# Ten projection units of the second block moved between the rounds of its state-space chunks, and residual rows kept in device memory

## The chip, the cores and the metric

One core of one Trainium2 chip runs the kernel as one launch. The metric is device time in microseconds, the median of several runs. The core's engines, each with an instruction stream of its own that runs in program order, are TensorE (PE, matmuls and transposes; PEld is its weight load), VectorE (DVE), ScalarE (ACT), GpSimd (POOL) and SyncE (SP); SP's and POOL's queues start the DMAs.

## The reference, cut to what matters

Two blocks run one after the other on x (512 tokens x 1024). The first (`first_block`) projects x, runs a convolution branch, a differential attention and a memory attention, and adds their gated sum. The second is the one that the change touches:

```
def second_block(x, c, ...):
    x = layer_norm_2(x, emb_ln_g, emb_ln_b)
    sh1, sc1, gt1, sh2, sc2, gt2 = split(silu(c) @ w_ada + b_ada, 6)
    h = x * (1.0 + sc1) + sh1
    p = h @ w_in                      # 1024 x (512 pu + 512 pv + 1824 rwkv)
    y_a = gmlp_spatial_gating(p[..., :MIX_A], p[..., MIX_A:2 * MIX_A], ...)
    y_b = rwkv7_time_mix(p[..., 2 * MIX_A:], ...)
    mix = concatenate([y_a, y_b]) @ w_out
    x = layer_norm_2(ALPHA * x + gt1 * mix, ln1_g, ln1_b)
    h = x * (1.0 + sc2) + sh2
    gu = h @ w_ffn_in
    f = (silu(gu[..., :2816]) * gu[..., 2816:]) @ w_ffn_out
    return layer_norm_2(ALPHA * x + gt2 * f, ln2_g, ln2_b)

def gmlp_spatial_gating(pu, pv, ln_g, ln_b, w_s, b_s):
    u = gelu(pu)
    v = layer_norm_2(gelu(pv), ln_g, ln_b)     # in 4 chunks of 128 tokens
    s = einsum('gts,bnsgd->bntgd', w_s * tril, v) + b_s
    return u * s

def rwkv7_time_mix(p, mu, ...):
    p = p + (token_shift(p) - p) * mu          # r, k, v: 512 each; wd 64, ad 64, gd 160
    decay = exp(-exp(-softplus(-(w0 + tanh(wd) @ w_up)) - 0.5))
    a = sigmoid(a0 + ad @ a_up);  g = sigmoid(gd) @ g_up
    kk = k * k_k, made unit length per head;  k = k * (1 + (a - 1) * k_a)
    state scan over the 512 tokens, 8 heads of 64 x 64:
        S = S * decay + (S @ -kk) (kk * a)^T + v k^T;  y = S @ r
    y = group_norm(y) + (sum(r * k * r_k)) * v
    return y * g
```

## The kernel before, in words

Every engine's program is written out by hand; semaphores join the programs, and each engine runs its own in order. Matmuls of fp32 data are made of three products: `mm3` (L642 to L645) multiplies hi by hi, lo by hi and hi by lo parts, so each projection needs its weights split. SP loads raw weights, 512 KB for one **unit**, into a ring of four; ACT copies the hi part (`feed_hi`, L691), DVE subtracts it for the lo part (`feed_lo`, L699), into a ring of three. The **units** of w_in_2 are: pu 0 to 3 (128 features each), pv (512 features, by token, as four units' worth of work), and rwkv 0 to 14 (0 to 3 r, 4 to 7 k, 8 to 11 v, 12 wd and ad, 13 and 14 gd). `feature_unit` is 24 matmuls (eight steps of `mm3`) of 128 x 512 into one PSUM bank, of which `units` has three. An rwkv unit is evicted by ACT times (1 - mu) (the "own token") and then DVE adds mu times the bank shifted by a token (`dve.wait_ge(*shift_done ...)`, L2390).

The order around the change is this. `pe_second_in` runs pu 0 and 1 (split early, while the first block ends), pu 2 and 3, pv, and then the fifteen rwkv units in SHIFT_ORDER, i = 0 to 14. Beside them DVE and ACT normalise the pv token tiles one for each i = 0 to 3 (`dve_spatial`: statistics L2416 and L2423, root on ACT, three passes, copy to `v_sg_hi` on ACT, remainder `v_sg_lo`), PE multiplies them by the spatial weights (`mm3` of 128 x 128) behind units 2 to 5, DVE adds the bias and multiplies by `u_T` (the gelu of pu, kept in SBUF), and ACT and DVE split the product y_a, i = 3 to 7. Features are 128 columns of r, k, v; `features(f)` for f = 0 to 3 is decay, inverse decay and the scaled copies that the chunk algorithm needs (PE two lora matmuls and a matmul of squares, some 20 passes of DVE and ACT, in seven steps), `tokens(f)` transposes four of them by PE, copied by ACT. HEAD_STEPS says how many steps of features(0), features(1), tokens(0), tokens(1) an engine takes after unit i.

After them come the rounds, where `chunks(f)` solves 64-token triangular systems (masks on DVE, copies on ACT, 64 x 64 matmuls L1366 to L1495 on PE) and `states(f)` passes on the state. `interleave` takes a step of each generator in turn, the same on every engine:

```
interleave(chunks(0), chunks(1), itertools.chain(features(2), features(3)))
interleave(itertools.chain(tokens(2), tokens(3)), chunks(2), chunks(3), states(0), states(1))
interleave(states(2), states(3), out_steps())
```

`out_steps` starts the output projection w_out_2 with y_a, waiting for the last `ya_lo`. Its result is added to the rows `x_rows` (512 x 1024 fp32 in SBUF, four tiles), followed by the row norm and the feed-forward part.

Of the kernel before, what the change touches and what calls it, by code (L numbers as in the profile page):

```python
# [8 lines left out]
FP32 = mybir.dt.float32  # L9
# [74 lines left out]
def unit_plan():  # L84
# [59 lines left out]
    for n in range(4):  # L144
        f(("pu", n), "w_in_2", n * P)
    t(("pv", 0), "w_in_2", MIX)
    for n in SHIFT_ORDER:
        f(("rwkv", n), "w_in_2", 2 * MIX + n * P)
# [21 lines left out]
EARLY = (("pu", 0), ("pu", 1), ("ffn_g", 0), ("ffn_u", 0))  # L170
# [118 lines left out]
def build(nc, dram, out):  # L289
# [118 lines left out]
    u_T = here("u_T", [P, FW, S])  # L408
# [9 lines left out]
    here = Map(nc, Y_AT + OFFSET, H_AT)  # L418
    y_a = here.pair("y_a", [P, FW, S])
# [4 lines left out]
    here, there = Map(nc, B_AT, M_AT), Map(nc, loose_at, END)  # L424
    work, tokens = [], []
    for n in range(2):
        LM0, LM1 = there(f"LM{n}a", [P, 2, TT, 3 * CHUNK]), here(f"LM{n}k", [P, 2, TT, 2 * CHUNK])
# [3 lines left out]
    state_at = there.at  # L431
    chunk_state = [(here(f"P_T{n}", [P, NC, CHUNK]), here(f"Z{n}", [P, NC, CHUNK])) for n in range(2)]
    there = Map(nc, state_at, END)
    f_sq, f_a, f_kk = ([scratch[n], None, scratch[n], None] for n in (2, 1, 6))
    f_sq[1], f_a[1], f_kk[1] = (there(f"f_{c}1", [P, S]) for c in ("sq", "a", "kk"))
    f_sq[3], f_a[3], f_kk[3] = scratch[7], here("f_a3", [P, S]), here("f_kk3", [P, S])
    here = Map(nc, H_AT, B_AT)
    y_b = here("y_b", [P, FW, 2, S], FP32R)
    here, there = Map(nc, Y_AT, H_AT), Map(nc, B_AT, M_AT)
    early_parts = {label: (here if n < 2 else there).pair(f"early_weight{n}", [P, UNIT]) for n, label in enumerate(EARLY)}  # L440
# [3 lines left out]
    sums_at, sums = here.at, {name: here.pair(f"sum_{name}", [P, KT // 2, M]) for name in ("S2", "S3", "S1", "S4")}  # L444
    sums_end = here.at
# [4 lines left out]
    ln_rows = [here(f"ln_rows{n}", [P, S]) for n in range(2)]  # L450
    hidden_at = []
# [30 lines left out]
    feature_places = bank_ring((4, 5, 6, 7))  # L482
# [4 lines left out]
    wide = bank_ring((0, 1, 2, 4, 5, 6, 7))  # L487
# [20 lines left out]
    sg_ring = place_ring((0, 1, 2, 3))  # L508
# [445 lines left out]
    def unit_bank(pe, label):  # L954
        return units.take(pe, label, taken[TAKEN_BY[label[0]]], *label)
# [392 lines left out]
    def pe_tokens(pe, f):  # L1348
# [3 lines left out]
        for n, (source, step) in enumerate(((AR[:, f, 0, :], "A"), (f_kk[f][:, :], "be"), (f_a[f][:, :], "ke"), (v_T[:, f, :], None))):  # L1352
# [8 lines left out]
            if n % 2:  # L1361
                yield
# [1988 lines left out]
```

## Time and profile before

| what | value |
|---|---|
| median of three runs | 1575.47 us (1568.75 to 1576.17) |
| profiled execution | 1572.88 us |
| its span on the core | 1570.8 us |
| PE busy in the span | 1518.1 us, 97% |
| DVE, ACT, POOL busy | 1093.5, 749.5, 191.9 us |

All rows are of the one profiled execution; times in the trace count from the start of its span. A busy PE is not PE at its peak, since ends of pipelined matmuls are modelled.

### The profile page before, as it was taken

The page shows a single profiled execution, that of the slowest core. Times are in us where ns is not written, and L with a number is a line of the kernel's source. Part 1 is how long each engine was busy: PE and PEld are TensorE (multiplying, and loading weights), DVE is VectorE, ACT ScalarE, POOL GpSimd, SP SyncE. Part 2 cuts the span into 40 slices and gives each one's busy share as a digit, 9 for nine tenths or more (in the row PEclk, how much of TensorE's full clock was granted, in tenths as well). Part 3 has the DMA queues.
Part 4 walks back from the last instruction along what each step waited for, and adds up shares of the span by engine and source line. Part 5 has one row for each costly group of instructions (what it writes and reads, how often), then busy time and mean ns, then how long its engine had stood idle before and what let it go on. Part 6 is the DMA issues. An engine that isn't in the chain of part 4 may idle for free.

```text
span 1570.8 us, 25892 instructions
## 1 busy us (share of the span) xinstructions
PE 1518.1 (97%) x10408; PEld 1252.6 (80%) x10408; DVE 1093.5 (70%) x1898; ACT 749.5 (48%) x1253; POOL 191.9 (12%) x159
## 2 busy tenths in 40 slices
PE   7999999999999999999999999988898999999998
PEld 6878786888888877777788888767767899989886
DVE  5999994666655478758544747886547978867556
ACT  5544455535522477747632625654424544444223
POOL 2435364500010000000004000000000000000000
PEclk9999999999999999999999999999999999999999
DMA  6323243454465323232424232210002233433331
GB/s 220 94 86 120 90 147 108 160 165 146 147 184 182 116 86 95 90 111 81 147 95 142 74 121 81 81 43 4 3 29 86 90 108 106 123 97 121 101 98 54
DMA packets 45798, 166.18 MB, mean 106 GB/s; under 512 B 5280, under 2 KB 5408, under 8 KB 45680
## 3 DMA queue, kind: packets, MB, share of 16 engines
q1 hardware_dynamic: 43056, 155.95, 30.8%
q0 software_dynamic: 2624, 8.59, 1.9%
q8 instruction: 83, 1.36, 0.4%
q14 instruction: 35, 0.29, 0.1%
HBM read 162.42 MB, written 2.10 MB: 105 GB/s over the span
## 4 chain that ended last, share of the span: by engine, by line
PE 79%; DVE 15%; ACT 3%; issue 2%; DMA 0%; SPq 0%; DVEq 0%; ACTq 0%
PE bank L643 24%; PE bank L645 24%; PE bank L644 23%; DVE bank L2390 7%; PE bank L1366 1%; PE bank L1218 1%; ACT scratch L654 1%; DVE small L2416 1%; DVE x_rows L2390 1%; PE bank L1197 1%; DVE scratch L2387 0%; DVE weight_lo L699 0%; PE bank L1463 0%; ACT weight_hi L691 0%; DMA x_in<-in_x 0%
## 5 line engine op out<-in xcount | busy, mean ns | idle before, releaser
L691 ACT ACTIVATE weight_hi<-raw 128x1024 fp32r<-128x1024 f32 x195 | 205.8, 1057 | 384.6 <-PE bank L645 381.1
L643 PE MATMUL bank<-h_T_hi,weight_hi 128*128 128x512 f32 (+1 forms) x848 | 342.0, 403 | 2.8 <-DVE conv_in L2387 2.1
L699 DVE TENSOR_TENSOR weight_lo<-raw,weight_hi 128x1024 fp32r<-128x1024 f32 x138 | 168.8, 1224 | 238.6 <-ACT weight_hi L691 238.6
L645 PE MATMUL bank<-h_T_hi,weight_lo 128*128 128x512 f32 (+1 forms) x848 | 329.8, 389 | 0.0
L644 PE MATMUL bank<-h_T_lo,weight_hi 128*128 128x512 f32 (+1 forms) x848 | 329.2, 388 | 0.0
L643 PEld LDWEIGHTS bank<-h_T_hi,weight_hi 128*128 128x128 f32 x848 | 160.1, 189 | 43.2 <-issue 8.5
L2390 DVE SCALAR_TENSOR_TENSOR bank<-conv_in,columns,bank 128x512 f32<-128x512 f32 x240 | 181.4, 756 | 8.3
L644 PEld LDWEIGHTS bank<-h_T_lo,weight_hi 128*128 128x128 f32 x848 | 160.3, 189 | 33.5 <-issue 3.6
L645 PEld LDWEIGHTS bank<-h_T_hi,weight_lo 128*128 128x128 f32 x848 | 159.8, 188 | 33.8
L699 POOL TENSOR_TENSOR weight_lo<-raw,weight_hi 128x1024 fp32r<-128x1024 f32 x57 | 141.8, 2488 | 154.1 <-ACT weight_hi L691 154.1
L643 PE MATMUL bank<-h_T_hi,half_weight_hi 128*128 128x256 f32 (+1 forms) x240 | 79.1, 330 | 0.0
L644 PE MATMUL bank<-h_T_lo,half_weight_hi 128*128 128x256 f32 (+1 forms) x240 | 79.1, 330 | 0.0
L645 PE MATMUL bank<-h_T_hi,half_weight_lo 128*128 128x256 f32 (+1 forms) x240 | 79.1, 330 | 0.0
L643 PE MATMUL bank<-branch_hi,weight_hi 128*128 128x512 f32 x192 | 75.8, 395 | 0.1
L645 PE MATMUL bank<-branch_hi,weight_lo 128*128 128x512 f32 x192 | 74.8, 389 | 0.0
L644 PE MATMUL bank<-branch_lo,weight_hi 128*128 128x512 f32 x192 | 74.7, 389 | 0.0
L643 PE MATMUL bank<-weight_hi,hidden_hi 128*128 128x512 f32 x176 | 68.5, 389 | 0.0
L644 PE MATMUL bank<-weight_lo,hidden_hi 128*128 128x512 f32 x176 | 68.5, 389 | 0.0
L645 PE MATMUL bank<-weight_hi,hidden_rest 128*128 128x512 f32 x176 | 68.5, 389 | 0.0
L643 PE MATMUL bank<-weight_hi,h_T_hi 128*128 128x512 f32 x160 | 62.5, 390 | 0.0
L645 PE MATMUL bank<-weight_hi,h_T_lo 128*128 128x512 f32 x160 | 62.3, 389 | 0.0
L644 PE MATMUL bank<-weight_lo,h_T_hi 128*128 128x512 f32 x160 | 62.3, 389 | 0.0
(500 smaller groups left out, 3193.0 us busy)
## 6 DMA issues: line engine op xcount, KB each, us to landing
raw<-in_weights SPq DMA_DIRECT2D x289, 512.0 KB, 3.5
x_in<-in_x SPq DMA_DIRECT2D x4, 512.0 KB, 5.8
x_rows<-in_x POOLq DMA_DIRECT2D x4, 512.0 KB, 4.9
out<-x_rows SPq DMA_DIRECT2D x3, 512.0 KB, 2.6
mem_in<-in_mem POOLq DMA_DIRECT2D x2, 512.0 KB, 4.2
ln_rows<-in_ln_g POOLq DMA_DIRECT2D x4, 256.0 KB, 4.4
ln_rows<-in_ln_b POOLq DMA_DIRECT2D x4, 256.0 KB, 5.1
silu_row<-in_c POOLq DMA_DIRECT2D x1, 512.0 KB, 6.6
```

The source lines that it names most:

```text
L643: pe.matmul(o, lhs[0], rhs[0], start=start, stop=False, skip_group_check=onto)
L644: pe.matmul(o, lhs[0], rhs[1], start=False, stop=False, skip_group_check=onto)
L645: return pe.matmul(o, lhs[1], rhs[0], start=False, stop=stop, skip_group_check=onto)
L654: return act.activation(o, i, func, bias=bias, scale=scale)
L691: act.activation(weight_parts(u)[0][:, :], raw[u % RAW][:, :], ACT.Copy).then_inc(*weight_hi.up(u))
L699: engine.tensor_tensor(lo[:, :], raw[u % RAW][:, :], view(hi[:, :]), ALU.subtract).then_inc(*ready.up(u))
L1197: done = pe.transpose(bank[:, cut(j)], s_ring["s", h, t, 0][:, cut(j)], ident[:, :])
L1218: pe.matmul(bank, ones_head[:, :], norm_ring_d[what, h], start=True, stop=True).then_inc(*norm_sum.up(what, h))
L1366: return pe.matmul(bank[lanes, cut(m, CHUNK)], lhs(m, rows), rhs(m, rows), start=True, stop=True)
L2390: return dve.scalar_tensor_tensor(out=o, in0=a, scalar=scalar, in1=b, op0=op0, op1=op1)
L2416: dve.bn_stats(found[:, 6 * n:6 * n + 6], source[:, cut(n, 512)]).then_inc(*dve_own.up())
```

## The change

Of w_in_2's units two rwkv units (12 and 4) take the early places of pu 0 and 1, seven rwkv units (HEAD_UNITS) stay in front of the rounds, and ten go into them as fills: six rwkv units (ROUND_UNITS) in the first round, and pu 0 to 3 in the second. A fill gives one `mm3`, three matmuls, after each step of chunks or features. As pu comes last, the spatial product is kept in `y_full`, the gelu of pu is taken in its PSUM bank, multiplied into `y_full`, and split into `y_a` at the end of the second round; `u_T` is gone. HEAD_STEPS takes features(0) already at i = 0, and PE takes the same steps as DVE and ACT. To make room in SBUF the four tiles of `x_rows` are written to device memory (`x_kept`) once the head's row work is done, and read back by POOL's queue after the ZY matmuls of f = 2 and 3; DVE's residual waits for them. Two banks are for fills, six for the other matmuls of the rounds (seven before). The transposes of tokens go 0, 3, 1, 2. Cut to its core:

```
-SHIFT_ORDER = (12, 13, 14, 0, 4, 1, 5, 8, 9, 2, 6, 10, 3, 7, 11)
+FIRST_UNITS = (12, 4)
+HEAD_UNITS = (0, 8, 5, 1, 9, 6, 2)
+ROUND_UNITS = (7, 3, 10, 11, 13, 14)
-HEAD_STEPS = {6: 1, 7: 3, 8: 2, 9: 2, 10: 2, 11: 2, 12: 2, 13: 2, 14: 2}
-PE_HEAD_STEPS = HEAD_STEPS | {10: 0, 11: 4}
+HEAD_STEPS = {0: 1, 1: 1, 2: 2, 3: 3, 4: 3, 5: 3, 6: 5}
...
+    for t in range(TT):
+        pool.dma_start(dram["x_kept"][cut(t), :], x_rows[t][:, :]).then_inc(*spilled[t].up())
+    for f in (2, 3):
+        pool.wait_ge(*pe_c.at(f, "ZY", 1))
+    for t in range(TT):
+        pool.wait_ge(*spilled[t].at())
+        pool.dma_start(x_rows[t][:, :], dram["x_kept"][cut(t), :]).then_inc(*reloaded[t].up())
...
+    def pe_fill(pe, labels, freed):
+        for label in labels:
+            hi, lo = parts[turn_of[index[label]] % SPLIT]
+            bank = fill_places.take(pe, label, freed, label[1])
+            pe.wait_ge(*lo_ready(index[label]))
+            for k in range(KT):
+                done = mm3(pe, bank, ..., k == 0, k == KT - 1)
+                if k == KT - 1:
+                    done.then_inc(*product.up(*label))
+                yield
...
-        interleave(chunks(0), chunks(1), itertools.chain(features(2), features(3)))
-        interleave(itertools.chain(tokens(2), tokens(3)), chunks(2), chunks(3), states(0), states(1))
+        interleave(chunks(0), fills[0], chunks(1), fills[0], itertools.chain(features(2), features(3)), fills[0])
+        interleave(itertools.chain(tokens(2), tokens(3)), chunks(2), fills[1], chunks(3), fills[1], states(0), states(1))
...
-        pe.wait_ge(*ya_lo.at(TT - 1))
+        pe.wait_ge(*ya_lo.at(FW - 1))
...
+    def act_fill_gates(act):
+        def gelu(n):
+            feed_hi(act)
+            act.wait_ge(*product.at("pu", n))
+            activate(act, fill_places["pu", n], fill_places["pu", n], ACT.Gelu_apprx_tanh).then_inc(*u_gelu.up(n))
+        for n in range(FW):
+            for k in range(KT):
+                if n and k == 0:
+                    gelu(n - 1)
+                yield
+        gelu(FW - 1)
+        yield
+        for n in range(FW):
+            act.wait_ge(*u_gated.at(n))
+            act.activation(y_a[0][:, n, :], y_full[:, n, :], ACT.Copy).then_inc(*ya_hi.up(n))
...
+    def dve_fill_round(dve):
+        for i, n in enumerate(ROUND_UNITS):
+            for k in range(KT):
+                if i and k == 1:
+                    feed_lo(dve)
+                    dve_shift(dve, ROUND_UNITS[i - 1], fill_places)
+                yield
```

Where the order of instructions changes is shown at three places. The first is DVE's first iterations of the head. Before, a weight split (L699), the shift of a unit (L2390) and the spatial work of token tile 0 (`scratch_68`) are followed at once by the next split:

```order
L699 TENSOR_TENSOR weight_lo<-raw_52,weight_hi 128x1024
L2390 SCALAR_TENSOR_TENSOR lora_in<-bank,columns,lora_in 128x511
L2416 BN_STATS small<-scratch_68 128x6
L2423 BN_AGGR small<-small 128x2
L2427 TENSOR_SCALAR scratch_68<-scratch_68,small 128x512
L2387 TENSOR_TENSOR scratch_68<-scratch_68,rows_157 128x512
L2908 TENSOR_TENSOR scratch_68<-scratch_68,rows_158 128x512
L2395 TENSOR_TENSOR v_sg_lo<-scratch_68,v_sg_hi 128x512
L699 TENSOR_TENSOR weight_lo<-raw_49,weight_hi 128x1024
```

Of the change, the same tile is `v_tile_165`, and the decay pass of features(0) (L3025 to L3029, on `scratch_68` and `scratch_73`) stands between it and the next split:

```order
L2471 TENSOR_TENSOR v_sg_lo<-v_tile_165,v_sg_hi 128x512
L3025 TENSOR_SCALAR scratch_68<-scratch_68 128x512
L3027 SCALAR_TENSOR_TENSOR scratch_73<-keep,scratch_68 128x512
L3029 TENSOR_TENSOR scratch_68<-scratch_73,scratch_68 128x512
L708 TENSOR_TENSOR weight_lo<-raw_51,weight_hi 128x1024
L2466 SCALAR_TENSOR_TENSOR v_T<-bank,columns,v_T 128x511
L2492 BN_STATS small<-v_tile_166 128x6
L2499 BN_AGGR small<-small 128x2
```

The features of f = 0 and 1 thus move up, from behind the spatial tiles to between them, with fewer units beside them. The second place is PE at the start of the rounds, where `Bw_149` and `Bw_150` are the operands of chunks(0) and chunks(1). Before:

```order
L1359 MATMUL bank<-ident,v_T 128x128 x4
L1417 MATMUL bank<-AR,Bw_149 64x128 x16
L1417 MATMUL bank<-AR,Bw_150 64x128 x16
L1334 MATMUL bank<-lora_in,lora_w 128x512
L1336 MATMUL bank<-lora_in,lora_w 128x512
L1366 MATMUL bank<-ident,LM0a 64x64 x16
L1366 MATMUL bank<-ident,LM1a 64x64 x16
```

Of the change, from the same step of chunks(0) on:

```order
L1457 MATMUL bank<-AR,Bw_149 64x128 x16
L652 MATMUL bank<-h_T_hi,weight_hi 128x512
L653 MATMUL bank<-h_T_lo,weight_hi 128x512
L654 MATMUL bank<-h_T_hi,weight_lo 128x512
L1457 MATMUL bank<-AR,Bw_150 64x128 x16
L652 MATMUL bank<-h_T_hi,weight_hi 128x512
L653 MATMUL bank<-h_T_lo,weight_hi 128x512
L654 MATMUL bank<-h_T_hi,weight_lo 128x512
L1374 MATMUL bank<-lora_in,lora_w 128x512
L1376 MATMUL bank<-lora_in,lora_w 128x512
```

Three matmuls of a projection unit now stand between any two steps. The third place is ACT at the end of the second round, where Z and k_T are copied for the states. Before:

```order
L2240 ACTIVATE Z_187<-bank 128x4x64 x2
L2243 ACTIVATE k_T<-bank 128x4x64 x2
L691 ACTIVATE weight_hi<-raw_51 128x1024
L2254 ACTIVATE scratch_72<-k_T 128x512
L2254 ACTIVATE scratch_73<-k_T 128x512
```

Of the change, with the gelu in the bank (L663) and the split of y_a (L2232):

```order
L2315 ACTIVATE Z_196<-bank 128x4x64 x2
L2318 ACTIVATE k_T<-bank 128x4x64 x2
L700 ACTIVATE weight_hi<-raw_50 128x1024
L663 ACTIVATE bank<-bank 128x512
L2232 ACTIVATE y_a_hi<-y_full 128x512 x4
L700 ACTIVATE weight_hi<-raw_51 128x1024
L2329 ACTIVATE scratch_72<-k_T 128x512
```

The last gelu and the hi parts of y_a stand behind these copies, and PE's first step of w_out_2 waits for what DVE makes of them.

## Rows read from the trace of the kernel before

**Rows 1.** The page: busy time, share, instructions; the chain by engine.

```profile
PE 1518.1 (97%) x10408; PEld 1252.6 (80%) x10408; DVE 1093.5 (70%) x1898; ACT 749.5 (48%) x1253; POOL 191.9 (12%) x159
...
PE 79%; DVE 15%; ACT 3%; issue 2%; DMA 0%; SPq 0%; DVEq 0%; ACTq 0%
```

**Rows 2.** Windows: busy time of each engine, granted clock, DMA.

```profile
core 0: us, PE busy (x) PEld busy (x) DVE busy (x) ACT busy (x) POOL busy (x), PEclk, DMA share, GB/s
901.30:1031.60 130.30, 129.98 (x602) 105.20 (x601) 89.88 (x128) 65.09 (x97) 1.65 (x3) 1.00 0.31 98
1031.60:1148.80 117.20, 97.50 (x3240) 84.13 (x3241) 75.43 (x137) 53.68 (x100) 0.00 (x0) 0.99 0.03 8
934.00:964.00 30.00, 30.00 (x145) 25.20 (x144) 17.95 (x26) 13.89 (x23) 0.00 (x0) 1.00 0.22 71
964.00:1000.00 36.00, 36.00 (x166) 28.10 (x165) 29.48 (x45) 22.02 (x32) 0.00 (x0) 1.00 0.28 89
1000.00:1031.60 31.60, 31.28 (x148) 24.85 (x147) 24.87 (x36) 21.52 (x32) 0.00 (x0) 1.00 0.26 83
```

**Rows 3.** Waits of PE, 1031.6 to 1148.8 us: total, times, longest.

```profile
PE bank L1366 <- DVE V L2387: 4.0, 2, 2.4
PE bank L1366 <- ACT AL L2224: 3.8, 3, 2.0
```

**Rows 4.** Timeline of DVE: start, duration, operation, idle time before it.

```profile
940.82 1.23 DVE L699 TENSOR_TENSOR weight_lo<-raw,weight_hi 128x1024 fp32r<-128x1024 f32 x1 [4.21 <-ACT weight_hi L691]
...
949.12 1.23 DVE L699 TENSOR_TENSOR weight_lo<-raw,weight_hi 128x1024 fp32r<-128x1024 f32 x1 [0.26 <-ACT weight_hi L691]
...
963.15 1.23 DVE L699 TENSOR_TENSOR weight_lo<-raw,weight_hi 128x1024 fp32r<-128x1024 f32 x1 [0.26 <-ACT weight_hi L691]
...
970.54 0.69 DVE L2387 TENSOR_TENSOR scratch<-scratch,u_T 128x512 f32<-128x512 f32 x1
971.15 1.22 DVE L699 TENSOR_TENSOR weight_lo<-raw,weight_hi 128x1024 fp32r<-128x1024 f32 x1
972.29 0.74 DVE L2390 SCALAR_TENSOR_TENSOR k_T<-bank,columns,k_T 128x511 f32<-128x511 f32 x1
```

**Rows 5.** Timeline of PE: a unit's first and last matmul, the first chunk matmul.

```profile
1022.71 0.48 PE L643 MATMUL bank<-h_T_hi,weight_hi 128*128 128x512 f32 x1
...
1028.02 0.39 PE L645 MATMUL bank<-h_T_hi,weight_lo 128*128 128x512 f32 x1
...
1031.62 1.10 PE L1417 MATMUL bank<-AR,Bw 64*64 64x128 f32 x32 [0.21 <-DVE v_T L2390]
```

**Rows 6.** Timeline of ACT: a table load, an exponential, a weight copy, last k_T copies.

```profile
943.54 1.28 ACT L649 ACT_TABLE_LOAD   x1 [2.18 <-DVE small L2423]
...
1001.23 0.63 ACT L654 ACTIVATE scratch<-scratch 128x512 f32<-128x512 f32 x1 [2.09 <-DVE scratch L2956]
...
1028.50 1.06 ACT L691 ACTIVATE weight_hi<-raw 128x1024 fp32r<-128x1024 f32 x1 [0.27 <-PE bank L645]
...
1147.85 0.67 ACT L2243 ACTIVATE k_T<-bank 128x256 f32<-128x256 f32 x2
```

**Rows 7.** Timeline of DVE: features(0) and features(1), first and last rows.

```profile
985.08 0.42 DVE L2918 TENSOR_SCALAR scratch<-scratch 128x512 f32<-128x512 f32 x1
...
1002.85 1.23 DVE L699 TENSOR_TENSOR weight_lo<-raw,weight_hi 128x1024 fp32r<-128x1024 f32 x1 [1.65 <-ACT weight_hi L691]
...
1004.65 1.28 DVE L2387 TENSOR_TENSOR scratch<-scratch,scratch 128x512 f32<-128x512 f32 x2
...
1026.01 1.22 DVE L699 TENSOR_TENSOR weight_lo<-raw,weight_hi 128x1024 fp32r<-128x1024 f32 x1
```

**Rows 8.** Windows in the second round; the clock is the third from the right.

```profile
1109.70:1112.60 2.90, 1.07 (x37) 0.99 (x34) 0.44 (x1) 0.68 (x2) 0.00 (x0) 1.00 0.00 0
1112.60:1116.00 3.40, 3.40 (x77) 3.35 (x72) 1.50 (x3) 0.00 (x0) 0.00 (x0) 0.52 0.02 5
```

**Rows 9.** Timeline of PE: the first matmul of the output projection.

```profile
1149.21 0.50 PE L643 MATMUL bank<-weight_hi,y_a_hi 128*128 128x512 f32 x1
```

**Rows 10.** DMA issues: operation, times, KB each, median us to landing.

```profile
x_rows<-in_x POOLq DMA_DIRECT2D x4, 512.0 KB, 4.9
```

More of the change, by code:

```diff
@@ L417, in build @@
     h2_T = here.pair("h2_T", [P, KT, S])
-    here = Map(nc, Y_AT + OFFSET, H_AT)
-    y_a = here.pair("y_a", [P, FW, S])
+    here = Map(nc, Y_AT, H_AT)
+    y_full = here("y_full", [P, FW, S])
+    key_masks_at = here.at
+    v_tiles = [here(f"v_tile{n}", [P, S]) for n in range(TT)]
     here = Map(nc, H_AT, B_AT)
@@ L450, in build @@
     ln_rows = [here(f"ln_rows{n}", [P, S]) for n in range(2)]
+    early_parts |= {label: place.pair(f"early_weight{n}", [P, UNIT]) for n, (label, place) in enumerate(zip(EARLY[2:], (here, last_sum)), 2)}
     hidden_at = []
@@ L954, in unit_bank @@
     def unit_bank(pe, label):
+        if label[0] == "rwkv":
+            return units.take(pe, label, shift_done, label[1])
         return units.take(pe, label, taken[TAKEN_BY[label[0]]], *label)
@@ L2141, in act_second_in @@
         head = head_features(lambda f: act_features(act, f), lambda f: act_tokens(act, f))
[L2142 removed]
+        for i, n in enumerate(HEAD_UNITS):
             feed_hi(act)
[L2144 to L2146 removed]
+            act_own_token(act, n, units)
             if i < TT:
@@ L2871, in dve_second_in @@
         dve.wait_ge(*rows_loaded.at("emb", 1, 1))
-        for n in range(4):
-            if n >= 2:
-                feed_lo(dve)
+        for n in range(2):
             for half in range(2):
                 dve_gain_rows(dve, "emb", n, half, rows).then_inc(*moved.up("emb", n, half))
-        feed_lo(dve, KT // 2)
+        for n in FIRST_UNITS:
+            dve_shift(dve, n, units)
+        feed_lo(dve)
+        for n in range(2, 4):
+            for half in range(2):
+                dve_gain_rows(dve, "emb", n, half, rows).then_inc(*moved.up("emb", n, half))
@@ L2896, in dve_second_in, with dve_shift @@
-            head_steps(head, i)
+            head_steps(head, i)
+    def dve_shift(dve, n, banks):
+        o, p = shift_target(n), banks["rwkv", n]
+        dve.wait_ge(*shift_own.at(n))
+        fused(dve, o[:, 1:S], p[:, 0:S - 1], column("mu_shift_2", n), o[:, 1:S], ALU.mult, ALU.add).then_inc(*shift_done.up(n))
+    def dve_fill_round(dve):
+        for i, n in enumerate(ROUND_UNITS):
+            for k in range(KT):
+                if i and k == 1:
+                    feed_lo(dve)
+                    dve_shift(dve, ROUND_UNITS[i - 1], fill_places)
+                yield
+        feed_lo(dve)
+        dve_shift(dve, ROUND_UNITS[-1], fill_places)
+        yield
@@ new lines, in dve_fill_gates, with gated @@
+    def dve_fill_gates(dve):
+        def gated(n):
+            feed_lo(dve)
+            dve.wait_ge(*sg_out.at(TT - 1))
+            dve.wait_ge(*u_gelu.at(n))
+            mult(dve, y_full[:, n, :], y_full[:, n, :], fill_places["pu", n]).then_inc(*u_gated.up(n))
+        for n in range(FW):
+            for k in range(KT):
+                if n and k == 1:
+                    gated(n - 1)
+                yield
+        gated(FW - 1)
+        yield
+        yield
+        for n in range(FW):
+            dve_rest(dve, y_a[1][:, n, :], y_full[:, n, :], y_a[0][:, n, :], ya_hi.at(n)).then_inc(*ya_lo.up(n))
+        yield
```

164 lines of the change are left out of this document (92 added, 72 removed).

## The prediction

> **What bounds the kernel now.** I first read the page's busy times and its chain: TensorE (PE) is busy 97% of the span, and the chain that ended last is 79% PE and 15% VectorE (DVE) [rows 1]. The change touches one region, so the rest of the working is about that region, and I read it with the windows [rows 2]. From 901.3 to 1031.6 us stands the **head**: the projection units of the second block, with the spatial gating and features(0), features(1) on the side. PE is busy 129.98 of its 130.3 us, so the head is bound by PE. From 1031.6 to 1148.8 us stand the **rounds**. There PE is busy 97.5 of 117.2 us and idle 19.7 us. The waits of the rounds name what it waits for: small matmuls that need a DVE or ScalarE (ACT) result of the chain just before, the longest 2.4 us [rows 3].
>
> So the change has an obvious gain, 19.7 us of idle PE to fill. The question is what the head does when its PE work is taken away. DVE's timeline tells that [rows 4]. Between the weight splits at 940.82, 949.12 and 963.15 lie 8.3 us and then two iterations of 7.0 us each, and the split at 949.12 was not held up by PE: it waited 0.26 us, whereas the split at 940.82, like those ahead of it, waited 4.21 us where PE paced it. From 949 us on, DVE and ACT hand one token tile back and forth (statistics on DVE, root on ACT, three passes on DVE, copy on ACT, remainder on DVE) in the order of the program, and one iteration takes 7.0 us of which DVE works about 60% (17.95 of 30 us) [rows 2]. I call this in-order pair **the lane**. In the kernel before, PE has enough units queued to be busy beside it.
>
> **The change part by part.**
>
> *PE work moved.* A unit is 24 matmuls; its first starts at 1022.71 us, its last at 1028.02 [rows 5], so one start each 0.23 us and 5.44 us for the unit. Ten units leave the head: 54.4 us. They come back in the rounds, in pieces of three matmuls. The instruction count of PE does not change.
>
> *What the head then takes.* Units 2 and 3 of pu stood ahead of the pv unit. Without them the lane starts its first iteration 2 x 5.44 = 10.9 us sooner: the split of 940.82 comes at 929.9 us. From there I add up the lane by rows.
> - Four spatial iterations: 8.3 + 7.0 + 7.0, and for the last 963.15 to 971.15 (the start of the next split, 8.0 us) less two gating passes of 0.69 us [rows 4], 6.6 us. Together 28.9 us. Features(0) now lies between them and changes ACT's table, so one more table load of 1.28 us [rows 6] is paid: 30.2 us. One pass that writes y_full, 0.7 us like the pass at 970.54, makes 30.9 us.
> - Features(0), before: from 985.08 us [rows 7] to the end of ACT's last exponential at 1001.23 + 0.63 = 1001.86 us [rows 6], 16.8 us, less two units' split and shift (2 x (1.23 + 0.74) = 3.9) [rows 4] and one remainder (0.7), plus the two closing products, 1.28 us [rows 7]: 13.4 us. Its waits for ACT stay in that sum, since the engines run in order.
> - Features(1), before: from the split at 1002.85 us to the split at 1026.01 us, 23.2 us [rows 7], less four splits and shifts (7.9) and the products of features(0) (1.28): 14.0 us. The three units of i = 4 to 6 add 5.9 us again, three y_full passes 2.1 us.
> - Tokens(0) and tokens(1), transposed on PE and copied on ACT: 3 to 5 us after the last product. From the split that follows features(1), at 1026.01 us, to the first chunk matmul at 1031.62 us the kernel before takes 5.6 us [rows 5, 7], with a unit's matmuls in between, so I take 4 us.
>
> Sum: 929.9 + 30.9 + 13.4 + 14.0 + 5.9 + 2.1 + 4 = about 1000 us. PE, which has only seven units (38 us) and four spatial tiles left for these 70 us, must wait in it for the squares of features(0) and features(1), since its kk matmuls stand behind the second and the fifth unit and nothing behind them may pass. PE's waits here are long, so its clock matters. In the rows a gap of 2 us in round 2 (1109.7 to 1112.6) is followed by 3.4 us at a granted clock of 0.52, which is the 1.2 GHz level [rows 8]. The 77 small matmuls of that stretch would take 2.3 us at the mean of the rounds (97.5 us for 3240), so such a fall costs 1.1 us. It comes once more here, after the longest wait; being inside the head it is covered there unless it reaches into the rounds, where I count it. Because a lane walked leaves out semaphores I add 2 us: rounds begin at about 1002 us, not 1031.6. **The head gives back 29.6 of the 54.4 us taken out of it.** Bounds: if every wait in the lane stays and ACT's extra sigmoids (two table loads) are in line, 1008 us (23.6 us back); if the waits partly vanish, 998 us (33.6 us).
>
> *What the rounds take up.* Added: 54.4 us of PE. Beside it DVE gets ten splits of 1.23 us, six shifts of 0.74 us and eight gating and remainder passes of 0.69 us, some 22 us on top of 75.4; ACT gets ten copies of 1.06 us, ten evictions of 0.6 us and two or three table loads, some 23 us on top of 53.7. Both stay below the time that the rounds will take (some 155 us), so PE bounds them. The most that can be hidden is the idle 19.7 us. Some of it stays: the first and last steps of a round have no fill beside them that is free to run, and a fill of 0.68 us cannot cover a wait of 2.4 us. I take 16 us, with bounds 10 (the fills cover only their own 0.68 us at some 15 waits) and 20. Rounds: 117.2 + 54.4 - 16 = 155.6 us.
>
> A second measure of this room is a rule of the page "Perfetto Trace Analysis", section "Identifying the Most-Contended Engine", of the Trainium skill: judge TensorE by the busy share of its weight loads, not of its matmuls. By the rows that share is 84.13 of 117.2 us = 0.72 in the rounds and 105.2 of 130.3 = 0.81 in the head, so the rule would leave 117.2 x (1 - 0.72/0.81) = 13 us to fill instead of 19.7, and the sum would be 3 us worse.
>
> *The end of round 2.* The output projection now needs the gated remainder of unit pu 3, whose fill is the last. Behind the last k_T copy ACT copies a weight (1.06), takes the gelu (about 0.6, as other passes over 512 columns) and writes four y_a_hi tiles (0.6 each), and DVE writes the last remainder (0.7): 4.7 us [rows 6]. Before, the first projection matmul starts at 1149.21 us [rows 9], 0.7 us after the last k_T copy ends at 1147.85 + 0.67. The difference is 4.0 us if the last fill ends with the chain's last matmul, and about 2.5 us if it ends earlier and the gelu overtakes the copies. **+3.2 us.**
>
> *Spill and reload.* Four 512 KB transfers each way from POOL's queue, landing in 4.9 us each [rows 10]. The DMA share is 0.03 in the rounds [rows 2]. The reload starts when the last ZY matmuls are done and is needed at the first residual, one whole output half later (four token tiles, over 20 us of PE at 0.23 us a matmul). I cost it at nothing. DVE's residual now waits for it, and behind that wait stand the row sums and the whole feed-forward part, so if the cover were gone it would cost up to 4 x 4.9 us = 20 us. Bounds 0 to 5. The early pair of units (rwkv 12 and 4 in the place of pu 0 and 1), the order of the token transposes and the ring of six banks move no work between engines in these stretches: nothing, with the PE work of the other units as cover.
>
> **Sum** against the profiled execution, 1572.9 us (its span is 1570.8; the median of the three runs, 1575.5, is 0.2% higher): +54.4 - 29.6 - 16 + 3.2 = +12.0, and +1.1 for one more stretch at the low clock: **about 1586 us**. With the bounds of the head (23.6 to 33.6), of the rounds (10 to 20) and of the end, this case alone reaches from 1576 to 1600.
>
> **Rivals.**
> 1. *The rounds swallow more than the idle time* (faster). PE's 97.5 busy us in the rounds are 3240 small matmuls with a weight load each; if a 512-column matmul between them lets those loads and the pipeline's ends run underneath, the floor is the weight loads, 84.1 us, and 33 us may be hidden, not 16. With a head that gives 33 us back: 54.4 - 33 - 33 + 3 = -9, **1564 us**. For it: the busy time of pipelined matmuls is modelled. Against: the same weight loads also bound the big units. It decides if the rounds last less than 140 us. The Trainium skill ("Perfetto Trace Analysis", section "Optimization Strategy") says interleaving regimes with different most-contended engines may help; these rows show a head bound by PE and rounds bound partly by waits, which is that condition.
> 2. *Only the idle time, but all of it* (no change). The head gives 31 us, the rounds 20, the end costs 1: +4 us, **1577 us**. For it: PE's waits in the rounds are short and many.
> 3. *Fills and chains take turns* (much slower). A unit's split, eviction and shift (1.2 + 1.1 us on ACT and DVE, then 0.7) stand in the same in-order queues as the chains' masks and copies, so each fill delays the chain by about what it covers, and nothing is hidden: 54.4 - 29.6 - 0 + 3.2 + 1.1 = +29, **1602 us**. For it: the waits of the rounds are for DVE and ACT [rows 3]. Against: both are under two thirds busy there [rows 2]. It decides if the rounds last over 167 us.
> 4. *The DVE lane is shorter than I walk it* (faster). DVE's busy time in 934 to 1031.6 us is 17.95 + 29.48 + 24.87 = 72.3 us [rows 2]; less eight units' split and shift (15.8) and the gating (4.9), 51.6 us. Without a single wait the rounds would begin at 983 us, and the sum would be -6, **1567 us**. Against: each wait in it is a hand-over between two engines that run in order.
>
> **How the numbers follow.** Forecast 0.50, rival 1 0.13, rival 2 0.22, rival 3 0.09, rival 4 0.06. What lies within 0.5% of the median (1567.6 to 1583.3 us) is about what a measurement of this kernel can't tell from no change. Faster: rivals 1 and 4, 0.19. Same: rival 2 and a sixth of the forecast, 0.30. Slower: the rest of it and rival 3, 0.51. The range that holds eight in ten leaves out half of rival 3 and most of rival 1: 1565 to 1601 us; the forecast's own is 1576 to 1600.
>
> **What would show it.** Right: the first chunk matmul starts at about 100 us after the head's begin (29 to 30 us sooner than before), PE shows two waits of 5 to 16 us for the squares in the head, DVE's iterations there are 9 to 11 us long, the rounds last 150 to 160 us with under 6 us of PE idle, and the output projection starts 5 to 6 us after the last fill. Wrong: rounds that begin before 990 us or last under 140 us (faster), or rounds over 165 us with PE idle beside fills (rival 3), or a residual that waits for its reload.

## The result, and the profile after

The changed kernel takes 1611.17 us (median of four runs, 1609.59 to 1613.71) against 1575.82 us: 1.0236 times as long, 95% interval 1.0202 to 1.027. Forecast were 1586 us, with a range up to 1601: the direction was right and the size a third of what came. The profiled execution of the change took 1613.71 us, 40.8 us more than the 1572.88 us of before.

The page's busy times and its chain, the counterparts of [rows 1], hardly tell the two apart: PE is busy 96% instead of 97%, the chain is PE again.

```profile
PE 1549.0 (96%) x10408; PEld 1260.2 (78%) x10408; DVE 1094.0 (68%) x1898; ACT 757.1 (47%) x1258; POOL 195.5 (12%) x167
...
PE 79%; DVE 15%; ACT 4%; issue 2%; DMA 0%; DVEq 0%; SPq 0%; ACTq 0%
```

PE's busy time grew by 31 us although it runs the same 10408 instructions. The windows (columns as in [rows 2]) of the head, of the rounds and of the first stretch behind them say where:

```profile
901.30:1010.74 109.44, 86.02 (x364) 66.43 (x362) 69.93 (x104) 47.62 (x71) 3.75 (x7) 0.84 0.28 93
1010.74:1183.36 172.62, 166.75 (x3490) 125.14 (x3489) 96.00 (x162) 78.20 (x129) 2.13 (x4) 0.99 0.12 40
1183.36:1222.50 39.14, 38.87 (x217) 26.77 (x218) 16.09 (x37) 10.93 (x15) 0.00 (x0) 0.94 0.20 66
```

The same windows of the kernel before, with its rounds cut at the first chunk matmul and the first matmul of the output projection:

```profile
1031.62:1149.21 117.59, 97.89 (x3248) 84.43 (x3248) 75.42 (x138) 53.66 (x100) 0.00 (x0) 0.99 0.03 8
1149.21:1185.85 36.64, 36.64 (x220) 25.56 (x218) 16.14 (x37) 9.94 (x14) 0.00 (x0) 1.00 0.15 44
```

Three differences make the 40.8 us:

| stretch | forecast | measured | apart |
|---|---|---|---|
| head, to the first chunk matmul (1031.62, now 1010.74) | -29.6 | -20.9 | +8.7 |
| rounds, to the first matmul of w_out_2 (117.6, now 172.6) | +41.6 | +55.0 | +13.4 |
| behind it (421.6 to the span's end, now 428.4) | +1.1 | +6.8 | +5.7 |

The rounds hold 54.4 us more units and got 55.0 us longer, so against the kernel before the interleaving gained nothing net. Yet PE's waits there did go. These are the waits of PE from the head to the end of the rounds, in the form of [rows 3]:

```profile
PE bank L1380 <- ACT f_sq L2246: 9.3, 1, 9.3
PE bank L652 <- DVE y_a_lo L2471: 5.2, 1, 5.2
PE bank L1380 <- ACT scratch L2246: 5.1, 1, 5.1
PE bank L652 <- DVE y_full L2965: 3.7, 1, 3.7
PE bank L1399 <- ACT AL L2285: 3.2, 1, 3.2
PE bank L1391 <- DVE v_T L2463: 2.1, 1, 2.1
```

Inside the rounds nothing is left but the 5.2 us for the last y_a; the other large ones are the head's. Of 19.7 us of idle PE 0.7 remain besides. But PE's busy time in the rounds is 166.75 us, where 97.89 + 54.4 = 152.3 were to be expected: 14.5 us more for the same matmuls, at the same mean clock of 0.99. PE's timeline shows where a matmul of a fill costs more than in a unit, where starts are 0.23 us apart [rows 5]:

```profile
1015.99 0.39 PE L653 MATMUL bank<-h_T_lo,weight_hi 128*128 128x512 f32 x1
1016.22 0.40 PE L654 MATMUL bank<-h_T_hi,weight_lo 128*128 128x512 f32 x1
1016.54 1.15 PE L1406 MATMUL bank<-ident,LM0a 64*64 64x64 f32 x32
1017.62 0.50 PE L652 MATMUL bank<-h_T_hi,weight_hi 128*128 128x512 f32 x1
1017.96 0.39 PE L653 MATMUL bank<-h_T_lo,weight_hi 128*128 128x512 f32 x1
1018.19 0.40 PE L654 MATMUL bank<-h_T_hi,weight_lo 128*128 128x512 f32 x1
1018.51 0.27 PE L1406 MATMUL bank<-ident,LM1a 64*64 64x64 f32 x2
```

The first chunk matmul (tile 64*64) starts 0.32 us after the last matmul of a fill (tile 128*128), and the second matmul of a fill 0.34 us after the first. The profile names no wait here. This is what the experiments take apart first.

### The profile page after: what moved, and what is told of

It is laid out like the page before. It is cut to its first block, busy times and chain, and to the rows that moved or that the text cites. A ratio compares the mean times of both kernels' runs of the same rounds, so it can differ in the third digit from the quotient of the medians.

```text
span 1611.8 us, 25908 instructions
## 1 busy us (share of the span) xinstructions
PE 1549.0 (96%) x10408; PEld 1260.2 (78%) x10408; DVE 1094.0 (68%) x1898; ACT 757.1 (47%) x1258; POOL 195.5 (12%) x167
## 4 chain that ended last, share of the span: by engine, by line
PE 79%; DVE 15%; ACT 4%; issue 2%; DMA 0%; DVEq 0%; SPq 0%; ACTq 0%
PE bank L652 24%; PE bank L654 22%; PE bank L653 22%; DVE bank L2466 7%; PE bank L1406 3%; DVE weight_lo L708 1%; ACT weight_hi L700 1%; PE bank L1236 1%; DVE small L2492 1%; ACT scratch L663 1%; DVE x_rows L2466 1%; PE bank L1215 1%; PE bank L1503 0%; DVE scratch L2463 0%; DVE scratch L2466 0%
## 5 line engine op out<-in xcount | busy, mean ns | idle before, releaser
L652 PE MATMUL bank<-h_T_hi,weight_hi 128*128 128x512 f32 (+1 forms) x848 | 351.1, 414 | 3.2 <-DVE conv_in L2463 2.1
```

The costliest lines, as they stand in the source:

```text
L652: pe.matmul(o, lhs[0], rhs[0], start=start, stop=False, skip_group_check=onto)
```

## The experiments

Two theories for the rounds: (A) each passage between 64x64 tiles and full 128x128 matmuls costs PE time, so many small fills are dear; (B) the passages are free, and waits or the clock make the rounds long. Two for the head: (L) DVE and ACT set its length and PE only follows; (P) PE's own waits set it. Each kernel was timed beside the kernel before, which had medians of 1571.6 to 1573.1 us there.

**Larger fills.** `fill6` gives two steps at every second place and `fill12` four at every fourth (shown):

```
             for k in range(KT):
-                done = mm3(pe, bank, ..., k == 0, k == KT - 1)
+                for j in range(k, k + 4) if k % 4 == 0 else ():
+                    done = mm3(pe, bank, ..., j == 0, j == KT - 1)
```

> The change with fills of two steps (six matmuls) instead of one (three), each at every second place. Theory A (a fill costs about 0.3 us beyond its matmuls, because PE passes from 64x64 tiles to 128x128 matmuls and back): in the rounds 62 separate fills become about 35, so about 8 us are saved, 1603 us, and PE still has almost no wait in the rounds. Theory B (fills are free, the rounds are long because PE is handed results late or because its clock is low after the head's waits): the larger fills delay the chains more, 1611 us or above.

> The change with fills of four steps (twelve matmuls, 2.7 us) at every fourth place. Theory A: about 20 separate fills instead of 62, 12 us saved at the borders, some 3 us of waits of the chains come back: 1602 us. Theory B: longer than the change, 1613 us or above, since the chain steps between two fills wait uncovered.

Measured: 1604.04 us (ratio to before 1.0197, interval 1.0176 to 1.0219) and 1600.79 us (1.0181, 1.0154 to 1.0209), against 1.0236 of the change. By their times the two are not apart from each other; the windows of the traces tell them apart. The windows of the rounds, first of `fill6`, then of `fill12`:

```profile
1006.11:1174.11 168.00, 159.76 (x3489) 125.46 (x3488) 95.84 (x162) 77.83 (x129) 2.13 (x4) 1.00 0.13 41
```

```profile
1009.51:1174.38 164.87, 154.97 (x3489) 126.54 (x3488) 96.20 (x162) 77.93 (x129) 2.13 (x4) 1.00 0.14 41
```

In the three traces the 240 fill matmuls stand in 65, 39 and 20 separate groups, and PE is busy 166.75, 159.76 and 154.97 us in the rounds: 7.0 us for 26 groups and 4.8 us for 19, so 0.27 and 0.25 us a group, each time. PE's idle time grows from 5.9 to 8.2 and 9.9 us as the groups get fewer. The clock is 0.99, 1.00 and 1.00 in the three, so it is not the clock. That is theory A, and B, by which larger fills had to be slower, falls. (That the rounds of `fill6` begin 4.6 us sooner than those of the change is not the fills' doing: its head is the same, but began 3.5 us sooner in that execution; more on that under `head11`.)

**The border by itself.** `bench` puts matmuls whose results are not read ahead of the rounds of the change:

```
+        for _ in range(16):
+            tiles(32)           # 64x64 tiles
+            wide_ones(3)        # 128x512
+        tiles(16 * 32)
+        wide_ones(16 * 3)
+        (the same with narrow(16), 128x64 with 128x128 weights, for tiles(32))
```

> The change with extra matmuls ahead of the rounds, whose results nobody reads: 16 times (32 of 64x64 tiles, then 3 of 128x512), then the same 512 and 48 in two blocks, then 16 times (16 of 128x64 with full 128x128 weights, then 3 of 128x512), and these in two blocks. Theory A: the alternating tiles take about 16 x 0.3 = 5 us longer than the blocks, and the alternating full-size ones under 1 us longer. Theory B: no difference in either pair (under 1 us).

Measured in one execution, the alternating tiles and then the two blocks, by windows of this kernel:

```profile
1014.42:1060.88 46.46, 46.46 (x1074) 38.87 (x1073) 0.00 (x0) 0.00 (x0) 0.00 (x0) 1.00 0.01 3
1060.88:1102.10 41.22, 41.22 (x1076) 39.26 (x1075) 0.00 (x0) 0.00 (x0) 0.00 (x0) 1.00 0.01 3
```

The same matmuls take 46.46 us in turn and 41.0 us in blocks (the next stretch begins at 1101.90): 5.4 us for 16 turns, 0.34 us each, with no other engine at work and the clock at 2.4 GHz throughout. Of the second pair the blocks can't be compared whole, as the clock fell in the narrow one (more on that at the end), but its start can, where the clock was still 1.00. A turn of the alternating part, and the first 16 matmuls of the narrow block:

```profile
1101.90 1.87 PE L1615 MATMUL bank<-h_T_hi 128*128 128x64 f32 x16
1103.61 0.94 PE L1619 MATMUL bank<-h_T_hi 128*128 128x512 f32 x3
1104.39 0.30 PE L1615 MATMUL bank<-h_T_hi 128*128 128x64 f32 x2
...
1141.59 1.87 PE L1615 MATMUL bank<-h_T_hi 128*128 128x64 f32 x16
```

A turn takes 39.69 / 16 = 2.48 us (its window stands at the end). In the blocks the narrow matmuls start 0.112 us apart, before the clock falls, and the wide ones 0.227 us apart at a clock of 1.00, so 16 and three of them take 1.79 + 0.68 = 2.47 us: the same. Between narrow and wide matmuls that both use full-size weights, a passage costs nothing that these rows show; it is the passage between 64x64 tiles and full-size ones that costs. The page "TensorEngine Tiling (Array Packing)" of the Trainium skill, section "Key Properties", says that changing the tiling mode drains TensorE; it gives no figure. The two pairs of `bench` agree with it, and the runs put the price at 0.25 to 0.34 us for a passage there and back.

**No interleaving.** `nofill` runs the ten units as a block between the head and the rounds:

```
+        for fill in fills:
+            interleave(fill)
-        interleave(chunks(0), fills[0], chunks(1), fills[0], itertools.chain(features(2), features(3)), fills[0])
+        interleave(chunks(0), chunks(1), itertools.chain(features(2), features(3)))
```

> The change, but the ten units run as a block between the head and the rounds, nothing between the chunk steps. If the interleaving gains about as much as its borders cost (theory A), the time is that of the change less the wait for the last y_a and less the slow clock behind it, 4 to 6 us: 1605 to 1608 us, with the rounds at 117 us as in the kernel before and 20 us of PE idle in them. If the interleaving hides the idle time and the loss is elsewhere (theory B), the 20 us of idle time come on top: 1625 us or more.

Measured: 1612.98 us (1.0248, 1.0223 to 1.0274), which by its interval can't be told from the change. The block takes 55.0 us (the first chunk matmul moves from 1010.74 to 1065.72) and the rounds 120.9, together 175.9 against 172.6 of the change. So by the traces interleaving in pieces of three gains 3 us over not interleaving at all.

```profile
1065.72:1186.59 120.87, 98.84 (x3249) 84.70 (x3249) 79.30 (x143) 56.70 (x104) 1.64 (x4) 0.97 0.03 9
```

The expected 4 to 6 us at the end did not come: these rounds are 3.3 us longer than those before, with one gap of 5.1 us between starts at their first identity step (PE waits 4.5 us there for a mask of DVE) and a mean clock of 0.97. B's 1625 us is refuted.

**The head.** `kklate` leaves DVE's and ACT's programs alone and gives PE its own steps, which put the matmuls of the squares one unit later:

```
+PE_HEAD_STEPS = {0: 1, 2: 1, 3: 5, 4: 1, 5: 5, 6: 5}
...
-            head_steps(head, i)
+            head_steps(head, i, PE_HEAD_STEPS)
```

> The change with PE's matmuls of the squares one unit later in the head (behind the third and the sixth unit instead of the second and the fifth); DVE, ACT and all else unchanged. Theory L (the hand-overs of DVE and ACT set the head's length, PE only follows): PE waits less at the squares and more behind them, the rounds start within 3 us of the change (1010.7 us), time 1608 to 1612 us. Theory P (PE's own waits and the low clock behind them set it): the first two waits of 5 and 10 us are filled with a unit each, the rounds start 8 us sooner or more, 1603 us or less.

Measured: 1602.61 us (1.0186, 1.0155 to 1.0217). The rounds begin at 1004.62 us instead of 1010.74, 6.1 us sooner, between the marks of L and of P, and last 172.4 us, as in the change.

```profile
1004.62:1176.97 172.35, 166.66 (x3490) 125.15 (x3489) 95.97 (x162) 78.24 (x129) 2.13 (x4) 0.99 0.12 39
```

PE still waits 19 us in this head, but elsewhere, and DVE no longer waits for it where it did. Rows of ACT and of DVE in the change show PE's lateness on its way: ACT's copy of the second token tile waits for PE's spatial matmuls of the first, and DVE's remainder waits for ACT; later ACT's weight copy waits for a unit of PE, and DVE's split for ACT. First ACT, then DVE:

```profile
951.02 0.63 ACT L2193 ACTIVATE v_sg_hi<-v_tile 128x512 fp32r<-128x512 f32 x1 [4.51 <-PE bank L654]
...
990.42 1.06 ACT L700 ACTIVATE weight_hi<-raw 128x1024 fp32r<-128x1024 f32 x1 [4.87 <-PE bank L654]
```

```profile
951.69 0.69 DVE L2471 TENSOR_TENSOR v_sg_lo<-v_tile,v_sg_hi 128x512 fp32r<-128x512 f32 x1 [3.14 <-ACT v_sg_hi L2193]
...
991.52 1.23 DVE L708 TENSOR_TENSOR weight_lo<-raw,weight_hi 128x1024 fp32r<-128x1024 f32 x1 [3.85 <-ACT weight_hi L700]
```

The same two instructions of DVE in `kklate`:

```profile
949.67 0.69 DVE L2472 TENSOR_TENSOR v_sg_lo<-v_tile,v_sg_hi 128x512 fp32r<-128x512 f32 x1 [0.76 <-ACT v_sg_hi L2194]
...
985.56 1.22 DVE L709 TENSOR_TENSOR weight_lo<-raw,weight_hi 128x1024 fp32r<-128x1024 f32 x1
```

So PE's lateness comes to 2.4 + 3.9 = 6.3 us, about what the rounds begin sooner. (DVE also waits 0.9 us for the squares in the change and not in `kklate`, but there its next wait, for ACT, is longer by as much: 2.6 us for 1.7.) PE is late in the change because it stood before the squares, and then ran slowly; windows of the change around its two long waits, with the clock third from the right:

```profile
935.35:940.83 5.48, 0.39 (x3) 0.03 (x1) 3.24 (x5) 3.93 (x6) 0.00 (x0) 0.81 0.00 0
940.83:944.50 3.67, 3.67 (x7) 2.25 (x8) 3.60 (x6) 1.38 (x2) 0.00 (x0) 0.50 0.20 18
...
970.80:981.15 10.35, 1.03 (x4) 0.03 (x1) 8.32 (x14) 6.62 (x11) 0.00 (x0) 0.50 0.15 49
981.15:985.50 4.35, 4.35 (x8) 2.79 (x9) 1.84 (x3) 3.10 (x4) 0.00 (x0) 0.50 0.02 7
```

After each wait the next matmuls run at 1.2 GHz, 0.43 us apart instead of 0.23. So P holds for 6.3 of the 8.7 us that the forecast had missed in the head. The rest of the head is set by the hand-overs between DVE and ACT, as L says: they bound it as long as PE is not late for them.

**More units in the head.** `head11` leaves 7, 3, 10 and 11 there:

```
-HEAD_UNITS = (0, 8, 5, 1, 9, 6, 2)
-ROUND_UNITS = (7, 3, 10, 11, 13, 14)
-HEAD_STEPS = {0: 1, 1: 1, 2: 2, 3: 3, 4: 3, 5: 3, 6: 5}
+HEAD_UNITS = (0, 8, 5, 1, 9, 6, 2, 7, 3, 10, 11)
+ROUND_UNITS = (13, 14)
+HEAD_STEPS = {0: 1, 1: 1, 2: 2, 3: 2, 4: 2, 5: 2, 6: 2, 7: 2, 8: 1, 9: 1, 10: 2}
```

> The change with four more rwkv units in the head (7, 3, 10, 11, with the steps of the features spread over eleven units) and only two (13 and 14) as fills of the first round; pu stays in the second. Theory L: each unit adds its split and shift, 2 us, to the head and fills PE's waits there, so the rounds start at about 1019 us; they lose 21.8 us of units and 8 us of borders and get back 5 to 8 us of idle time, 150 us: about 1596 us. Theory P: the head grows by the four units' 21.8 us, about 1610 us.

> As the one before, with fills of four steps (twelve matmuls). By the borders (0.35 us each): some 30 of its 48 fills merge away, 8 us less and 3 us of waits back: about 1591 us. If borders cost nothing: 1596 us or more.

> As the one before, with the four pu units and 13 and 14 as fills of the first round and none in the second, so that y_a is split early in the second round. The wait for the last y_a (4 to 5 us) and the slow clock behind it (2 us) should go, while the 8 us of idle time of the second round come back in part: 1588 us if the first round takes up six units as it did in the change, 1594 us if it doesn't.

Measured: `head11` 1596.8 us (1.0154, 1.013 to 1.0178), `head11_f12` 1594.42 us (1.0139, 1.0114 to 1.0164), `head11_ya` 1590.95 us (1.012, 1.0099 to 1.014). In `head11` the rounds begin at 1011.79 us, 1 us later than in the change, but its head also began sooner in that execution. The first 128x512 matmul of the head, in the change and in `head11`:

```profile
901.57 0.40 PE L652 MATMUL bank<-weight_hi,h_T_hi 128*128 128x512 f32 x1
```

```profile
897.96 0.40 PE L652 MATMUL bank<-weight_hi,h_T_hi 128*128 128x512 f32 x1
```

From there to the first chunk matmul the head takes 109.2 us in the change and 113.8 in `head11` (113.3 and 113.2 in the other two): four units, 21.8 us of PE, cost the head 4 to 5 us. So PE was idle there for most of what these units take, which is L, and of the 8 us of extra splits and shifts that I had added about half came. In the change, `fill12`, `kklate` and `both`, whose heads are compared above, the head begins within 0.7 us of the same time. The rounds last 156.1 (150 expected; PE is idle for 14 us of them, and the mean clock is 0.96), 152.3 and 147.9 us in the three. The larger fills gain 3.9 us in the rounds where 5 net were expected. Moving the split of y_a away from the end removes its wait (no wait of PE over 2.5 us is left in the rounds) and gains 4.3 us there.

**Both repairs.** `both` is `fill12` and `kklate` in one.

> The change with both repairs, fills of four steps and PE's squares one unit later in the head. If the borders in the rounds and PE's lateness in the head are two separate losses, their gains add: fills of four steps gave 10 us and the later squares 8 to 9 us of 1611 us, so about 1592 us, the rounds start at about 1004 us and last about 165 us. If they are one loss seen twice (a low clock carried from the head into the rounds), the sum is no better than the better of the two: 1601 us.

Measured: 1596.69 us (1.0159, 1.0138 to 1.0179). By the trace the two add up: the rounds begin at 1003.93 us and last 164.3 us, so the first matmul of w_out_2 comes 15.1 us sooner than in the change; `fill12` alone gave 9.0 there and `kklate` 6.4. By the medians it is 14.5 against 10.4 + 8.6, the difference being about what the stretch behind the rounds varies by from one execution to the next (below).

**A version meant to beat the kernel before.** `placed` keeps 17 units in front (eleven rwkv units in the list, pu 0 to 3 behind them, the early two), features(0) behind the spatial tiles, and gives only 13 and 14 as fills:

```
+HEAD_UNITS = [("rwkv", n) for n in (0, 8, 5, 1, 9, 6, 2)] + [("pu", n) for n in range(4)] + [("rwkv", n) for n in (7, 3, 10, 11)]
+ROUND_UNITS = (13, 14)
+SLOTS = {2: 2, 8: 3, 11: 4, 20: 3, 35: 4}      # place in the round: steps
+HEAD_STEPS = {4: 2, 5: 2, 6: 3, 11: 3, 12: 3, 13: 3, 14: 2}
+PE_HEAD_STEPS = {4: 1, 5: 1, 6: 5, 11: 1, 12: 2, 13: 4, 14: 4}
```

> Built on the change: the head keeps eleven rwkv units and then pu 0 to 3 (17 units with the early ones and pv's work apart), features(0) behind the spatial tiles, PE's squares late; only 13 and 14 are fills, all in the first round, as five groups of 2, 3, 4, 3 and 4 steps in front of the steps ahead of which PE waited in the kernel before (after chunk steps 0, 2, 3, 6 and 11). By the borders and the lane: a head bound by PE that is 10.9 us shorter than before (rounds start at about 1021 us), 10.9 us of units in the rounds less 8 to 9 us of covered waits plus 1.8 us of borders (about 121 us), y_a split in the second round with no wait behind it: 1566 us, 8 us under the kernel before. If spill, reload, the six-bank ring or the table loads of the four gelus cost more than seen so far: 1575 us or more.

> As the one before, but the sixteen steps stand one by one behind the first sixteen steps of the round. By the borders (0.35 us each, 16 instead of 5: 4 us) and waits that three matmuls cover only in part (some 3 us): 5 to 7 us longer than the one before, 1572 us. If only the amount of work moved counts: the same time.

> As the two before, but the sixteen steps stand together behind the first chunk step, where they cover nearly nothing: the covered waits (8 to 9 us) come back, the borders are saved: 7 to 8 us longer than the first, 1573 us, about the kernel before.

Measured: 1587.47 us (1.0094, 1.0078 to 1.0111), 1586.46 us (1.009, 1.0074 to 1.0106) and 1592.23 us (1.013, 1.0115 to 1.0145). None beats the kernel before, and the first expectation missed by 21 us. The rounds begin at 1030 us, not 1021, and last 133.3 us, not 121. The head is 2.9 us shorter than before, where 10.9 were expected; why was not tried. PE is idle 21.9 us in the rounds, more than in the kernel before, and the waits of PE in the rounds of `placed` are for the same chain results, only longer:

```profile
PE bank L1404 <- DVE V L2449: 4.4, 2, 3.3
PE bank L1514 <- ACT AL L2293: 3.9, 1, 3.9
PE bank L1404 <- DVE LM1a L2449: 2.9, 1, 2.9
```

So with few fills a fill in front of a wait did not remove it: a unit's weight copy and eviction now stand on ACT and DVE in the same place. That these are what lengthens the waits is read from the order and was not tried. Another cause stands untested beside it, the clock. The heads and the rounds of `placed`, and then of `placed_none`, whose mean clock in the rounds is 0.96 and 0.93, where the kernel before had 0.99:

```profile
902.54:1029.95 127.41, 122.85 (x555) 98.02 (x553) 84.59 (x120) 61.30 (x88) 3.75 (x7) 0.97 0.35 112
1029.95:1163.27 133.32, 111.41 (x3297) 95.30 (x3296) 81.26 (x145) 62.57 (x111) 1.08 (x3) 0.96 0.04 11
```

```profile
897.90:1022.36 124.46, 119.57 (x554) 96.38 (x553) 84.52 (x120) 61.00 (x88) 3.75 (x7) 1.00 0.35 113
1022.36:1163.43 141.07, 114.38 (x3298) 98.62 (x3297) 81.19 (x145) 62.59 (x111) 1.09 (x3) 0.93 0.04 13
```

Placing against scattering made no difference (1587.5 and 1586.5 us; 5 groups of fills in the one trace, 11 in the other), standing together where nothing is covered cost 5 us.

## Why the prediction was wrong

*The bound of the head.* Right in kind: DVE and ACT bound it, PE waited before the squares of features(0) and features(1) at the places named, 5.1 and 9.3 us, and `head11` shows PE time free there. The step that failed is that PE "must wait in it" and that its slow clock there "is covered": both were taken as free. The lane needs PE's spatial products and the units that PE makes, so PE's waits, with the 1.2 GHz behind them, came back to the lane as 6.3 us: an iteration of DVE took 9.5 to 14.4 us there, not 9 to 11. A second term was too small: 4 us from the last product to the first chunk matmul, which took 6.0 (1004.70 to 1010.74), with the transposes at a mean clock of 0.56:

```profile
1004.01 0.69 DVE L2463 TENSOR_TENSOR f_a<-f_a,scratch 128x512 f32<-128x512 f32 x1
```

```profile
1002.97:1010.74 7.77, 5.66 (x21) 3.74 (x19) 3.02 (x5) 2.63 (x5) 0.00 (x0) 0.56 0.23 70
```

I had 1002 us for the first chunk matmul; it was 1010.74, and with the squares later 1004.62. The 2 us that I had added for semaphores are a guess that no row gives. Rival 4, a lane without waits that ends at 983 us, is refuted.

*What the rounds take up.* The forecast 16 us of idle time were even 19.0 (all but 0.7 of the 19.7). That is what rival 2 had said of the rounds, whose head of 31 us back did not come. Rival 3, fills and chains taking turns, had rounds over 167 us as its mark, and they lasted 172.6; but its mechanism is refuted, since PE is hardly idle beside the fills. The failed term is one that the sum did not have: the fills' own price. I took 54.4 us for ten units wherever they stand, at 0.23 us a start, but 65 groups cost 14.5 us by the busy time for the passage between tile shapes, 0.22 us each (0.25 to 0.27 by the larger fills, 0.34 in `bench`). (My 5.44 us for a unit was a little low: 24 starts at the spacing of [rows 5] make 5.54, and the block of `nofill` took 55.0 us for ten, which would leave 13.9 us for the borders.) They nearly cancel the gain. A sign of the price stood in the trace of before: its first wide matmul behind 64x64 ones starts at 1149.21 us [rows 9], and the second 0.34 us later, not 0.23:

```profile
1149.55 0.40 PE L644 MATMUL bank<-weight_lo,y_a_hi 128*128 128x512 f32 x1
```

I had read the row for its start only. Rival 1, that wide matmuls would hide the small ones' loads, pointed the wrong way: busy time went up. The other measure of the room, by weight loads (13 us), was too low for the waits, and has no place for the borders either.

*The end of round 2.* +3.2 us forecast; PE waits 5.2 us there. The kernel before stood 1.6 us just ahead of that place, where the profile names no releaser, so the end cost +3.6; in the sum below the 1.6 us are among the idle time taken up. The idle time before, and then the wait of the change:

```profile
1148.83 0.46 PE L1515 MATMUL bank<-Z,P_T 64*64 64x64 f32 x8 [1.56 <-issue]
```

```profile
1183.36 0.80 PE L652 MATMUL bank<-weight_hi,y_a_hi 128*128 128x512 f32 x1 [5.15 <-DVE y_a_lo L2471]
```

The clock after it was the underestimated part: the first 39 us of the output projection run at a mean of 0.94, 2.6 us more than the same matmuls took before, where I had 1.1.

*Spill and reload.* Right: the eight transfers land in 9.8 and 5.2 us each, and none of the waits of DVE or PE behind the rounds is for the reloaded rows.

```profile
x_kept<-x_rows POOLq DMA_DIRECT2D x4, 512.0 KB, 9.8
x_rows<-x_kept POOLq DMA_DIRECT2D x4, 512.0 KB, 5.2
```

*Behind the rounds.* 4.3 us of the profiled execution arise between the first and the last 128x256 matmul of the feed-forward part (226.0 us, before 221.7), where the change has the same instructions. The last section shows that kernels whose code there is the same have either length, so I do not put them down to the change.

Added up against the forecast: head +8.7, borders +14.5, idle time taken up -3.0, the wait for y_a +2.0, behind the rounds +5.7 (the clock, the feed-forward part): 27.9, where 27.7 us lie between 1586 and 1613.7.

## What to carry to other kernels

Price a filler by what stands on both sides of it: before work of one matmul shape is cut into pieces between work of another, find in the trace one place where the two already meet, and multiply what it costs by the number of pieces; here few large pieces beat many small ones although they left waits open. And when units are taken away from an engine that had run ahead of two others, look at what those two need from it next: its waits are free only if nothing that the two wait for stands behind them, which is a matter of where the waiting instruction stands in its queue. Here moving the matmuls of the squares behind one more unit gave 6 us, and four units more, 21.8 us of PE, cost 4 to 5 us.

## What the runs showed of the hardware that was not expected

- A passage from 64x64 tiles to 128x512 matmuls and back cost PE 0.22 to 0.34 us, without any wait that the profile names, and counts as busy time. From 128x64 matmuls with full-size weights to 128x512 and back it cost nothing (2.48 us for a turn, 2.47 in blocks).
- PE's clock can fall while PE is never idle. In `bench` it fell to 0.50, the 1.2 GHz level, within a block of 128x64 matmuls, back to back (mean 0.57 in the first of its windows, 0.50 in the second), while blocks of 64x64 tiles and of 128x512 ran at 1.00, and so did the same narrow matmuls in turn with wide ones:

```profile
1101.90:1141.59 39.69, 39.69 (x306) 37.59 (x305) 0.00 (x0) 0.00 (x0) 0.00 (x0) 1.00 0.00 1
1141.59:1165.00 23.41, 23.41 (x127) 23.41 (x125) 0.00 (x0) 0.00 (x0) 0.00 (x0) 0.57 0.00 1
1165.00:1192.89 27.89, 27.89 (x132) 27.89 (x132) 0.00 (x0) 0.00 (x0) 0.00 (x0) 0.50 0.00 1
```

- In some of the profiled executions the 128x256 matmuls of the feed-forward part are mostly 118 ns apart and in others 113, at a granted clock of 1.00 in both and with equal code: those of the change, `fill6`, `nofill`, `head11_ya` and `placed_none` have the longer spacing over part or all of that stretch, those of before, `fill12`, `kklate`, `head11`, `head11_f12`, `both`, `placed` and `placed_one` the shorter. It is worth 4.3 us of the profiled execution here, and the four times of the change (1609.6, 1609.7, 1612.7, 1613.7) are spread as much. Each kernel was profiled once, so whether it goes with the execution or with the kernel, and what sets it, stays open.
- The head does not begin at the same time in every execution of the same code: its first 128x512 matmul starts at 897.9 to 902.5 us of the profiled executions of the change and its variants. A time counted from the start of the span is compared safely only after this is looked at. What sets it stays open.
- Equal code with equal waits can run at another clock: `placed`, `placed_one` and `placed_none` have the same head and the same three waits of 1.5 us of PE in it, but the mean clock of the head is 0.97 in the trace of `placed` and 1.00 in that of `placed_none`, and the head takes 127.4 and 124.5 us.
